# Early dots of the last gather stage inside a routing pass, in a two-layer decoder with retrieved experts

**Profile.** The page is one execution under the profiler, slowest core; times in us unless marked ns, Lnnn a source line. Parts: engine busy times, 40 slices in busy tenths (PEclk is TensorE's granted clock), DMA queues, the critical chain, the costliest instruction groups (busy, mean ns, idle before and its releaser), DMA issues. The chain is left out here.

```text
span 3340.0 us, 30691 instructions
## 1 busy us (share of the span) xinstructions
PE 2291.4 (69%) x10632; PEld 1308.9 (39%) x10632; DVE 1974.3 (59%) x4625; ACT 350.8 (11%) x657; POOL 1978.6 (59%) x2053
## 2 busy tenths in 40 slices
PE   6889907886857787997947787998688500770176
PEld 4869905355711475334711375333453100110011
DVE  7668996228694577118695387317830999009800
ACT  2121002001200211111200211111110000000000
POOL 0001565665577655676567665677666577777675
PEclk8988558997989987897979988797799855995599
DMA  9556998999999999999999999999999889999998
GB/s 391 182 199 217 409 409 334 409 409 345 402 409 393 379 409 406 357 409 394 401 390 391 379 408 403 331 409 405 389 405 409 326 347 410 409 409 409 409 409 352
DMA packets 347315, 1257.73 MB, mean 377 GB/s; under 512 B 38288, under 2 KB 40592, under 8 KB 347168
## 3 DMA queue, kind: packets, MB, share of 16 engines
q0 software_dynamic: 294912, 1073.87, 81.6%
q1 hardware_dynamic: 52256, 181.94, 14.3%
HBM read 1253.57 MB, written 2.10 MB: 376 GB/s over the span
## 5 line engine op out<-in xcount | busy, mean ns | idle before, releaser
L1604 POOL DMA_INDIRECT ring<-in_u,idx x1024 | 974.6, 952 | 937.9 <-DVE dots L896 451.1
L896 DVE CUSTOM_DVE_ANT_0 ring<-ring,h_now 128x1024 f32<-128x1024 f32 x976 | 1157.7, 1218 | 314.0 <-DMA ring<-in_u,idx 296.8
L351 PE MATMUL acc<-ring,spread 128*32 128x512 f32 x4096 | 925.2, 607 | 460.1 <-DMA ring<-in_v,idx_by_k 455.8
L1604 POOL DMA_INDIRECT ring<-in_v,idx_by_k x1024 | 1000.2, 977 | 401.2 <-issue 237.8
L351 PEld LDWEIGHTS acc<-ring,spread 128*32 128x32 f32 x4096 | 216.0, 110 | 1067.8 <-issue 1055.3
L445 PE MATMUL bank<-hT,wring 128*128 128x256 f32 x2048 | 462.0, 386 | 0.8 <-ACT tmp L1422 0.8
L445 PEld LDWEIGHTS bank<-hT,wring 128*128 128x128 f32 x2048 | 393.5, 194 | 72.4 <-issue 18.8
L1268 DVE TENSOR_REDUCE f_nm<-bank 128x1 f32<-128x128 f32 (+3 forms) x64 | 31.3, 490 | 290.1 <-PE bank L687 290.1
L896 DVE CUSTOM_DVE_ANT_0 ring<-ring,htok 128x1024 f32<-128x1024 f32 x48 | 57.1, 1224 | 170.9 <-DMA ring<-in_u,idx 170.1
L1422 ACT ACTIVATE tmp<-bank 128x256 f32<-128x256 f32 (+3 forms) x212 | 92.3, 436 | 568.5 <-PE bank L445 456.3
L445 PE MATMUL bank<-tmp,wring 128*128 128x256 f32 x512 | 117.6, 392 | 23.3 <-DVEq L1296 20.1
(11 more groups left out here) (203 smaller groups left out, 2024.8 us busy)
## 6 DMA issues: line engine op xcount, KB each, us to landing
wring<-in_wt SPq DMA_DIRECT2D x260, 512.0 KB, 6.8
ring<-in_mt SPq DMA_DIRECT2D x76, 512.0 KB, 8.0
ring<-in_u,idx POOLq DMA_INDIRECT x1024, 12.1
ring<-in_v,idx_by_k POOLq DMA_INDIRECT x1024, 9.4
xT<-in_xt SPq DMA_DIRECT2D x1, 2048.0 KB, 8.5
out_xt<-xT SPq DMA_DIRECT2D x2, 1024.0 KB, 4.5
htok<-in_crow SPq DMA_DIRECT2D x1, 512.0 KB, 9.5
tmp<-in_masks SPq DMA_DIRECT2D x1, 512.0 KB, 14.9
```

The lines of the kernel that those rows point to most:

```text
L351: mm = pe.matmul(acc[g * QUAD:(g + 1) * QUAD, c], spread[:, g, t * QUAD:(t + 1) * QUAD], ring[:, slot_of(s, i), 512 * c:512 * (c + 1)], st ...
L896: dve.tensor_tensor_reduce(u, u, h, 1.0, 0.0, ALU.mult, ALU.add, dots[:, b % 2, k:k + 1]).then_inc(sem["dot_ready"], 1)
L1604: pool.indirect_dma_start(ring[:, slot_of(s, i)], None, table, bass.IndirectOffsetOnAxis(ap=rows, axis=0))\
```

**Starting point.**

| what | value |
|---|---|
| median of 3 runs | 3336.85 us (3333.29 to 3339.74) |
| profiled execution | 3341.89 us, span 3340.0 us |
| TensorE matmuls busy | 2291.4 us (69%) |
| VectorE busy | 1974.3 us (59%), of it 1157.7 us in 976 dots |
| gathers | 2048 of 512 KB, 81.6% of the 16 DMA engines' span |
| HBM traffic | 376 GB/s mean over the span; 409 GB/s in the full slices |
| idle time of GpSimd before the U gathers | 937.9 us, most of it ended by the dots, 451.1 us |

**Task.**

```python
def peer_ffn(h, w_q, sub_keys, u_tab, v_tab):
    def block(xb):                                   # 128 tokens
        q = (xb @ w_q).reshape(TB, PH, 2, PEER_DQ // 2)
        s = jnp.einsum('thpd,hpnd->thpn', q, sub_keys)
        s_half, i_half = lax.top_k(s, K)
        cand = (s_half[:, :, 0, :, None] + s_half[:, :, 1, None, :]).reshape(TB, PH, K * K)
        top_s, top_c = lax.top_k(cand, K)
        i0 = jnp.take_along_axis(i_half[:, :, 0], top_c // K, axis=-1)
        i1 = jnp.take_along_axis(i_half[:, :, 1], top_c % K, axis=-1)
        idx = i0 * NK + i1
        gate = jax.nn.softmax(top_s, axis=-1)
        a = jax.nn.gelu(jnp.einsum('td,thkd->thk', xb, u_tab[idx]), approximate=False)
        w = gate * a
        return jnp.einsum('thk,thkd->td', w, v_tab[idx])
```

**Modification.** Before the routing of the last half's second block, VectorE first catches up to one step behind the sums of an earlier block. Then, during the routing operations, the credit of time is spent on dots of the last half's first block, a step (two dots) for each 1.6 us of credit, up to 24 steps. The dots of that block read the token features from SBUF for their first 24 steps, not 3. In both passes of the attention, TensorE's program begins up to two more U steps behind the forget gate's sums and one behind each of two norm sums; VectorE makes these dots before its next marked place.

```diff
+AHEAD_STEPS = 24
...
+        def sums_at_of(b):
+            return [n for n, x in sums_at.items() if x == b][0]
+        LAST_SUMS = sums_at_of(TBH * (2 * NHALF - 1) - 2) + 1
+        AHEAD = WINDOW_END[-2] + AHEAD_STEPS
...
                 done(mm, f"f{hf}")
+                fill_dots(2)
...
                     done(mm, f"fms{hf}.{what}")
+                    fill_dots(1)
...
+            def h_from(b):
+                return AHEAD_STEPS if b == TBH * (2 * NHALF - 1) else LEAD
...
-                if j == LEAD:
+                if j == h_from(b):
                     dve.wait_ge(sem["h_loaded"], 2 * (b + 1))
-                h = htok[:, b // TBH % 2, b % TBH] if j < LEAD else h_now[:].rearrange("p a b -> p (a b)")
+                h = htok[:, b // TBH % 2, b % TBH] if j < h_from(b) else h_now[:].rearrange("p a b -> p (a b)")
...
             def work(us):
 
+                if ahead[0]:
+                    return work_ahead(us)
...
+            ahead = [False]
+            def work_ahead(us):
+                credit[0] += us
+                while dotted[0] < AHEAD and credit[0] >= share["U"]:
+                    credit[0] -= share["U"]
+                    dotted[0] += 1
+                    dots_of(dotted[0] - 1)
...
+                        if (r, tb) == (2 * NHALF - 1, 1):
+                            catch_up(LAST_SUMS)
+                            ahead[0], credit[0] = True, 0.0
                         route_heads(l, r, tb, 0, PH)
+                        ahead[0] = False
```

**Outcome.** The kernel now needs 0.84% more time.

The time after is 3367.49 us (median of 3 runs, 3361.84 to 3367.70) against 3336.85 us before: ratio 1.0084, 95% interval 1.0066 to 1.0102. The change costs about 31 us by the medians (28 us by the ratio, with an interval of 22 to 34 us).

What follows compares the result with a forecast made beforehand. The prediction took the kernel as bound by its stream of gathers. From 3336.9 us it added 12 for dots inside the routing and took off 4 for the attention: 3345 us, 8 times in 10 between 3322 and 3357.

Steps and rivals of the forecast that it cites:

- The stream of gathers bounds the kernel, and about 29 us are lost at the turn to the last window: Whole kernel: gathers at 1.28 us each set the time; from 2620 to 2700 us the stream lacks about 29 us.
- The dots moved ahead in the attention are worth -4 us: Attention: stream mostly full there anyway, so the moved dots only spare a few among the attention's units, -4 us in sum.
- VectorE waits about 15 us for the first row, 46 dots go in, and the dots inside the routing cost 12 us: Second block's routing: VectorE free 71 us later, 46 gathers worth 59 us brought forward, so the stream ends 12 us behind.
- the prediction's own sum: Routing pass: dots at 1.15 us each, the wait and 3 us for block sums, against 1.28 us per gather brought forward.
- The dots inside the routing merely shift the stream: Last routing pass: 46 dots at 1.15 us end routing 53 us later; gathers brought forward are worth 59 us.
- Slower: Whole kernel: the change makes it slower, chance 0.49, against faster 0.27 and the same 0.24.

**Why the prediction was right on the side and wrong on the size.**

The main cause of the 31 us: TensorE's program weaves steps of the gather stream into its other work by a credit of time. A U step (two gathers, used up by two dots on VectorE) is booked at 2.3 us, a V step (two gathers, used up by TensorE's matmuls) at 0.8 us. The extra U steps that the change begins in the attention are missing later, in the last routing pass. There the credit goes to V steps instead, and the last routing scores stand behind step 756 of the stream instead of 742. TensorE must wait for the rows of 14 more steps first, and VectorE starts the last routing at 2610.3 us instead of 2580.6 us. Meanwhile the V gathers run out, and GpSimd waits 32.7 us for the first indices. Beginning five U steps earlier in that pass, with nothing else changed in the kernel before, gave 3377.7 us. The whole change with that credit taken back (11.5 us) gave 3339.0 us, against 3367.5 us without, and 3336.8 us before.

- "The stream of gathers bounds the kernel, and about 29 us are lost at the turn to the last window": right. It is also why a later start of the routing goes to the time nearly in full: the lack at this turn rose from 29 to 62 us.
- "The dots moved ahead in the attention are worth -4 us": this is the step that failed. With the extra U steps in the attention alone, and no dot inside the routing pass, the kernel took 3369.7 us, +33 us. The prediction looked at what these steps do where they stand. It did not count how many V steps then stand before the last routing scores. That number was in the program: step 742 against step 756, at 2.56 us a step. There was a gain of about 5 us in the window beside the first attention pass (764.0 to 759.3 us), but it is not shown in the kernel's time: with the credit taken back, the whole change took 3339.0 us, and with the dots inside the routing pass alone the kernel took 3340.3 us.
- "VectorE waits about 15 us for the first row, 46 dots go in, and the dots inside the routing cost 12 us": mis-sized in two ways. With these dots alone the kernel took 3340.3 us, +3.5 us with an interval of -1 to +6. The wait did not come, as the credit of time first counts 8 V steps off, so that the first dot stands 17.8 us into the second block's routing; and 30 dots were ahead, not 46. By the prediction's own sum, 30 dots without a wait come to 30 x 1.15 + 3 - 30 x 1.28 = -1 us. In the whole change all 46 dots went in, since the routing started so late that the V steps were already counted off, and VectorE waited 3.3 us for rows; the first row was there 4.6 us after its issue, not 8.
- "The dots inside the routing merely shift the stream", as the sum has it, which prices a dot at its 1.15 us and nothing else: incomplete. Dots that read both inputs from SBUF slow GpSimd's issues of gathers from 0.94 to as much as 1.99 us. With the dots inside the routing pass alone, going over to the features in PSUM after 18 steps instead of 24 brought about 6 us (3333.7 us, 2.8 us below the kernel before, where 24 steps stood 3.5 us above it).
- "Slower" came out as forecast, but for the wrong part of the change, and so by luck: +8 was forecast, of it +12 from the dots inside the routing pass and -4 from the U steps in the attention; measured were +3.5 for the first alone and +33 for the second alone. The two do not add up to the 31 us: with the routing late, the dots inside it cost nothing more, 3367.5 against 3369.7 us.

**What to carry to other kernels.**

Where engines run fixed programs woven by credits or paces, work that is begun earlier at one place changes what is woven in at every later place until the queue is level again. Count for each gate that another engine waits for (here the last scores) how many steps of the shared stream stand in front of it, before and after the edit; the number times the price of a step is the shift. And where GpSimd issues the gathers that bound the kernel, look at how long each issue takes while VectorE works, not only at what it waits for. Here, reading the operand that all dots share from PSUM instead of SBUF six steps sooner took about 6 us off.

**What the runs showed of the hardware.**

A gather's issue on GpSimd took 0.94 us in nearly all places: in the kernel before, 1982 of the 2048 issues took at most 1.0 us. That holds also while VectorE made dots with one input in PSUM, one every 1.14 us. While VectorE made the same dots with both inputs in SBUF, one every 1.15 us, issues took up to 1.99 us, eight in a row behind the routing of the kernel with the dots inside it alone. Next to operations on 2048 elements with two SBUF inputs (2.29 us each) they took mostly 1.9 to 2.4 and up to 3.05 us, while next to a reduction of 2048 elements, with one input, one took 0.94 us:

```profile
2681.66 2.28 DVE L1227 TENSOR_REDUCE tmp<-tmp 128x128 f32<-128x2048 f32 x1
2688.43 2.29 DVE L1221 TENSOR_TENSOR tmp<-tmp,const 128x2048 f32<-128x2048 f32 x1
```

```profile
2682.85 0.94 POOL L1631 DMA_INDIRECT ring<-in_u,idx  x1 [0.30 <-issue]
2688.48 3.05 POOL L1631 DMA_INDIRECT ring<-in_u,idx  x1 [0.30 <-issue]
```

With 0.30 us between two issues, 1.99 us is one gather every 2.29 us, against 1.28 us at which the stream takes them: where VectorE reads its operand from cuts the supply of gathers to a little over half. The Trainium skill, "SBUF — State Buffer", section "SBUF: two separate sides", says that VectorE and GpSimd share a pair of SBUF ports under an exclusive lock, which VectorE's operations take in a two-port mode, or with two SBUF inputs when the GpSimd operation against them reads SBUF; these gathers read their row numbers from SBUF. The numbers here agree with it, the return to 0.94 us at the very dot that reads PSUM above all; that the lock itself is the mechanism was not isolated.
